# Accumulating transfers for the weight sums of a Strassen scheme in a decoder trunk

### What is the reference?

```python
h = rmsnorm(x, norm_g[l])
proj = jnp.einsum('bsd,de->bse', h, w_in[l])
...
y_a = spatial_gating(a_u, a_v, a_ws[l], a_b[l]) * jax.nn.silu(a_z)
y_b = short_gated_conv(b_bg, b_cg, b_x, b_conv[l]) * jax.nn.silu(b_z)
y_c = dsa_attention(c_q, c_k, c_v, i_q, i_k, i_w, rel_bias, topk) * jax.nn.silu(c_z)
m = (jax.nn.sigmoid(g_a) * (y_a @ p_a[l])
     + jax.nn.sigmoid(g_b) * (y_b @ p_b[l])
     + jax.nn.sigmoid(g_c) * (y_c @ p_c[l]))
x = x + m @ w_o[l]
return rmsnorm(x, final_g)
```

### Which lines change?

The six buffers for blocks on their way in become a ring of four and two set aside, chain and other. The block b11 is loaded into chain and split as P's operand; then a software transfer with accum_op adds b12 to it in place (U's operand), the next one b22 (W's), the next b21 (Z's). In the same way other holds b12 and gets b22 (V's). Each accumulating transfer is issued by GpSimd and waits until the operand before has been split. With sums in place of differences, the signs of the mixed tokens and of the evictions change. The 19 operands of a pair come in another order: Q, U, three plain ones, W, a plain one, V, two plain ones, Z, R, two plain ones, P of the next pair, four plain ones. P, W and V add up in one bank, sum_b, and ScalarE copies the bank out after each of them. The last two evictions of a pair are now ahead of the visits at its last operand.

```diff
@@ -70,14 +70,14 @@
 
 
 OPS = 19
-LOADS = 16
-DEEP = 6
-OP_P, OP_U, OP_W, OP_Q, OP_Z, OP_V, OP_R = 0, 1, 2, 3, 4, 5, 8
-PLAIN = (6, 7, 9, 10, 11, 12, 13, 14, 15, 16, 17, 18)
-LAST_X, FIRST_Y, LAST_Y = 12, 13, 18
-
-
-AFTER = (1, 3, 5, 6, 7, 8, 9, 10, 11, 12, 13, 14, 15, 16, 17, 18)
+LOADS = 14
+OP_Q, OP_U, OP_W, OP_V, OP_Z, OP_R, OP_P = 0, 1, 5, 7, 10, 11, 14
+PLAIN = (2, 3, 4, 6, 8, 9, 12, 13, 15, 16, 17, 18)
+RINGED = (0, 2, 3, 4, 6, 8, 9, 11, 12, 13, 15, 16, 17, 18)
+FIRST_X, LAST_X, FIRST_Y, LAST_Y = 2, 9, 12, 18
+
+
+AFTER = (2, 3, 3, 4, 6, 8, 9, 9, 12, 13, 13, 15, 16, 17, 18, 18)
 
 
...
-            return raw_loaded[slot], 16 * turn
-
-        def raw_of(i):
-
-            slot = load_turn(i)[0]
-            return raw[:, slot] if slot < RING else keep[:, slot - RING, 10 * N:12 * N]
+        def ring_loaded(p, o):
+
+            m = LOADS * p + RINGED.index(o)
+            return raw_loaded[m % RING], 16 * (SUB + m // RING + 1)
 
         def plain_loaded(slot, turn):
 
-            return raw_loaded[slot], 16 * (SUB + PAIRS * LOADS // DEEP + turn)
+            return raw_loaded[slot], 16 * (SUB + PAIRS * LOADS // RING + turn)
+
+        def raw_of(p, o):
+
+            if o in (OP_P, OP_U, OP_W, OP_Z):
+                return chain
+            return other if o == OP_V else raw[:, (LOADS * p + RINGED.index(o)) % RING]
...
+        chain, other = (keep[:, t, 10 * N:12 * N] for t in range(T))
...
+            def load_chain(p):
+
+                if p >= 1:
+                    sp.wait_ge(low_split, number(p - 1, OP_Z) + 1)
+                load_block(chain, p, 0, 0).then_inc(chain_loaded, 16)
+
+            def load_other(p):
+
+                if p >= 1:
+                    sp.wait_ge(low_split, number(p - 1, OP_V) + 1)
+                load_block(other, p, 1, 0).then_inc(other_loaded, 16)
+
             sp.wait_ge(sq_done, 2 * T)
+            load_chain(0)
+            load_other(0)
             for p in range(PAIRS):
-                for i in range(LOADS):
-                    x, k0 = load_place(i)
-                    at = LOADS * p + i
-                    if at >= 2:
-                        sp.wait_ge(low_split, raw_free(at))
-                    slot, _ = load_turn(at)
-                    sp.dma_start(raw_of(at).rearrange("p (k c) -> p k c", k=KS),
-                                 w_in_v[:, k0:k0 + KS, PAIR_COLS[p] + x * N:PAIR_COLS[p] + (x + 1) * N]).then_inc(raw_loaded[slot], 16)
+                for i, o in enumerate(RINGED):
+                    if i == 9 and p + 1 < PAIRS:
+                        load_other(p + 1)
+                    if i == 11 and p + 1 < PAIRS:
+                        load_chain(p + 1)
+                    m = LOADS * p + i
+                    sp.wait_ge(low_split, FIRST - RING + m + 1 if m < RING else
+                               number((m - RING) // LOADS, RINGED[(m - RING) % LOADS]) + 1)
+                    x, k0 = load_place(o)
+                    load_block(raw[:, m % RING], p, x, k0).then_inc(raw_loaded[m % RING], 16)
...
+            def add_block(dst, p, x, k0):
+
+                return pool.dma_start(dst.rearrange("p (k c) -> p k c", k=KS),
+                                      w_in_v[:, k0:k0 + KS, PAIR_COLS[p] + x * N:PAIR_COLS[p] + (x + 1) * N], accum_op=ALU.add)
+
+            def sum_u(p):
+
+                pool.wait_ge(low_split, number(p, OP_P) + 1)
+                add_block(chain, p, 1, 0).then_inc(chain_summed, 16)
+
+            def sum_w(p):
+
+                pool.wait_ge(low_split, number(p, OP_U) + 1)
+                add_block(chain, p, 1, KS).then_inc(chain_summed, 16)
+
+            def sum_z(p):
+
+                pool.wait_ge(low_split, number(p, OP_W) + 1)
+                add_block(chain, p, 0, KS).then_inc(chain_summed, 16)
+
+            def sum_v(p):
+
+                pool.wait_ge(other_loaded, 16 * p + 16)
+                if p == 0:
+                    pool.wait_ge(first_sum, 1)
+                add_block(other, p, 1, KS).then_inc(other_summed, 16)
...
+            sum_v(0)
+            sum_w(0)
             for c in range(KW):
+                if c % 2 == 0:
+                    sum_z(c // 2)
                 pool.wait_ge(iq_turned, c + 1)
                 spill(iq_b, iq_away, iq_spilled)
                 pool.wait_ge(iq_spilled, 64 * c + 64)
                 if c >= 1:
                     pool.wait_ge(index_done, c)
                 fetch(iq_x, iq_away, iq_landed)
+                if c % 2 == 0:
+                    sum_v(c // 2 + 1)
+                    sum_u(c // 2 + 1)
+                else:
+                    sum_w(c // 2 + 1)
+            sum_z(4)
 
...
+            sum_v(5)
+            sum_u(5)
+            sum_w(5)
+            sum_z(5)
+            sum_v(6)
+            sum_u(6)
+            sum_w(6)
+            sum_z(6)
...
+                act.wait_ge(*plain_loaded(g % RING, turn))
+                act.copy(wh[:, slot], raw[:, g % RING]).then_inc(high_split, 1)
 
             def split_pair(p, o):
 
-                n = FIRST + OPS * p + o
+                n = number(p, o)
                 act.wait_ge(sub_used, n - RING + 1)
-                first = LOADS * p
-                if o in (OP_U, OP_W, OP_Z, OP_V):
-                    act.wait_ge(sums_ready, 4 * p + 1 + (OP_U, OP_W, OP_Z, OP_V).index(o))
-                    src = raw_of(first + (1 if o == OP_V else 0))
+                if o == OP_P:
+                    act.wait_ge(chain_loaded, 16 * p + 16)
+                elif o == OP_U and p == 0:
+                    act.wait_ge(first_sum, 1)
+                elif o in (OP_U, OP_W, OP_Z):
+                    act.wait_ge(chain_summed, 16 * (3 * p + (OP_U, OP_W, OP_Z).index(o)))
+                elif o == OP_V:
+                    act.wait_ge(other_summed, 16 * p + 16)
                 else:
-                    at = first + load_of(o)
-                    act.wait_ge(*loaded(at))
-                    src = raw_of(at)
-                act.copy(wh[:, n % RING], src).then_inc(high_split, 1)
-
-            def split_next(p, o):
-
-                if o + RING < OPS:
-                    split_pair(p, o + RING)
...
@@ -754,19 +844,34 @@
                 if 15 <= cc < 22 and g == 4:
                     exponents(cc - 15)
 
+            def keep_product(p):
+
+                if p == 4:
+                    act.wait_ge(iq_turned, HEADS)
+                if PAIR_COLS[p] == A_Z:
+                    act.wait_ge(gate_step, 1)
+                act.wait_ge(sub_used, number(p, OP_P) + 1)
+                act.copy(pair_out(p, 0, 0), sum_b).then_inc(kept_b, 1)
+
+            split_next(FIRST + RING)
+            keep_product(0)
             for p in range(PAIRS):
-                for o in range(OPS):
+                for o in pair_order(p):
+                    n = number(p + 1 if o == OP_P else p, o)
+                    if o == OP_P:
+                        split_next(n + RING)
+                        keep_product(p + 1)
+                        continue
+                    split_next(n + RING)
+                    if o == OP_W:
+                        act.copy(pair_out(p, 1, 0), sum_b).then_inc(kept_b, 1)
+                    elif o == OP_V:
+                        if PAIR_COLS[p] == G_C + 2 * N:
+                            act.wait_ge(qk_spilled, 64 * HEADS)
+                            act.wait_ge(logit_done, HEADS)
+                        act.copy(pair_out(p, 0, 1), sum_b).then_inc(kept_b, 1)
                     for x, g in visits_at(o):
                         visit(2 * p + x, g)
-                    if o == LAST_X:
-                        act.wait_ge(tile0_done, CH2 + 2 * p + 1)
-                        act.wait_ge(part_ready, 3 * p + 2)
-                        act.copy(pair_out(p, 0, 0), sum_a).then_inc(evac[0], 1)
-                    split_next(p, o)
-                    if o == OP_P:
-                        if PAIR_COLS[p] == A_Z:
-                            act.wait_ge(gate_step, 1)
-                        act.copy(pair_out(p, 0, 0), sum_a).then_inc(kept_a, 1)
...
             def split_pair(p, o):
 
-                n = FIRST + OPS * p + o
-                first = LOADS * p
+                n = number(p, o)
                 dve.wait_ge(high_split, n + 1)
-                src = raw_of(first + (0 if o in (OP_U, OP_W, OP_Z) else 1 if o == OP_V else load_of(o)))
-                dve.tensor_tensor(wl[:, n % RING], src, wh[:, n % RING].bitcast(F32), ALU.subtract).then_inc(low_split, 1)
-                b11, b12, b22, b21 = (raw_of(first + i) for i in range(4))
-                if o == OP_P:
-                    dve.wait_ge(*loaded(first + 1))
+                dve.tensor_tensor(wl[:, n % RING], raw_of(p, o), wh[:, n % RING].bitcast(F32), ALU.subtract).then_inc(low_split, 1)
+                if o == OP_P and p == 0:
-                    dve.wait_ge(*loaded(first + 3))
-                    dve.wait_ge(low_split, n + 1)
-                    dve.tensor_tensor(b11, b21, b11, ALU.subtract).then_inc(sums_ready, 1)
```

(161 more changed lines are left out.)

51 lines of the change are left out of this document (20 added, 31 removed).

### What does the profiler show before the change?

One profiled execution on the slowest core, in us unless ns is written; L12 is line 12 of the kernel. 1 busy time (PEld: TensorE's weight loads), 2 busy tenths in 40 slices (PEclk: granted clock), 3 DMA queues, 4 the chain that ended last, 5 costly groups with the idle time before them and its releaser, 6 DMA issues.

```text
span 1089.0 us, 12591 instructions
## 1 busy us (share of the span) xinstructions
PE 1036.7 (95%) x4636; PEld 855.5 (79%) x4636; DVE 785.2 (72%) x979; ACT 526.4 (48%) x617; POOL 192.3 (18%) x276
## 2 busy tenths in 40 slices
PE   9998999999988989989899998989999999999997
PEld 7898878787767878778787877878887888888886
DVE  6468776868687786868789697877566566666455
ACT  6535544444454444546444453544345544544444
POOL 0101111111110026123232231123412001111003
PEclk9999999999999999999999999999999999999999
DMA  8767738374553837558494865748877567778663
GB/s 323 245 173 216 245 98 277 102 265 149 180 191 119 272 96 251 170 185 271 128 305 146 274 205 192 235 134 279 260 232 228 190 197 230 234 223 288 225 192 138
DMA packets 113785, 227.56 MB, mean 209 GB/s; under 512 B 9992, under 2 KB 16160, under 8 KB 113344
## 3 DMA queue, kind: packets, MB, share of 16 engines
q1 hardware_dynamic: 103680, 202.54, 57.7%
q0 software_dynamic: 9904, 23.75, 7.4%
q10 hardware_dynamic: 144, 0.52, 0.1%
HBM read 213.66 MB, written 13.12 MB: 208 GB/s over the span
## 4 chain that ended last, share of the span: by engine, by line
PE 75%; DVE 14%; ACT 5%; issue 2%; DMA 2%; POOL 1%; SPq 0%; DVEq 0%; ACTq 0%; POOLq 0%
PE psum L1515 14%; PE psum L1516 14%; PE psum L1517 14%; PE psum L1379 10%; PE psum L1381 10%; PE psum L1380 10%; DVE wl L878 5%; ACT wh L602 4%; DVE raw L887 1%; DVE raw L883 1%; DVE raw L891 1%; DMA early<-started 1%; DVE keep L1029 1%; DVE keep L887 1%; DVE keep L883 1%
## 5 line engine op out<-in xcount | busy, mean ns | idle before, releaser
L1515 PE MATMUL psum<-wh,hh 128*128 128x512 f32 x756 | 298.7, 395 | 4.7 <-DVE wl L878 4.7
L1516 PE MATMUL psum<-wl,hh 128*128 128x512 f32 x756 | 295.0, 390 | 0.0
L1517 PE MATMUL psum<-wh,hl 128*128 128x512 f32 x756 | 294.9, 390 | 0.0
L602 ACT CAST wh<-raw 128x1024 fp32r<-128x1024 f32 x175 | 183.1, 1052 | 221.7 <-PE psum L1517 131.9
L878 DVE TENSOR_TENSOR wl<-raw,wh 128x1024 fp32r<-128x1024 f32 x175 | 213.7, 1225 | 88.9 <-ACT wh L602 87.8
L866 DVE TENSOR_TENSOR wl<-raw,wh 128x1024 fp32r<-128x1024 f32 (+1 forms) x144 | 169.6, 1179 | 135.2 <-ACT wh L588 107.0
L588 ACT CAST wh<-raw 128x1024 fp32r<-128x1024 f32 x108 | 113.9, 1055 | 147.5 <-PE psum L1381 146.0
L1515 PEld LDWEIGHTS psum<-wh,hh 128*128 128x128 f32 x756 | 142.5, 188 | 37.3 <-DVE wl L878 5.4
L1517 PEld LDWEIGHTS psum<-wh,hl 128*128 128x128 f32 x756 | 142.3, 188 | 29.9
L1516 PEld LDWEIGHTS psum<-wl,hh 128*128 128x128 f32 x756 | 142.5, 188 | 29.4
L602 ACT CAST wh<-keep 128x1024 fp32r<-128x1024 f32 x91 | 95.1, 1051 | 116.7 <-PE psum L1517 70.4
(11 more groups left out here) (226 smaller groups left out, 1067.7 us busy)
## 6 DMA issues: line engine op xcount, KB each, us to landing
raw<-w_in SPq DMA_DIRECT2D x188, 512.0 KB, 5.1
keep<-w_in SPq DMA_DIRECT2D x76, 512.0 KB, 5.0
raw<-w_o SPq DMA_DIRECT2D x32, 512.0 KB, 4.3
raw<-w_in SPq DMA_DIRECT2D x24, 368.0 KB, 3.3
raw<-p_c SPq DMA_DIRECT2D x16, 512.0 KB, 3.8
raw<-p_a SPq DMA_DIRECT2D x16, 512.0 KB, 4.2
raw<-p_b SPq DMA_DIRECT2D x16, 512.0 KB, 5.0
early<-started SPq DMA_DIRECT2D x6, 768.0 KB, 11.2
```

Of the source, the lines that this page charges most:

```text
L602: act.copy(wh[:, n % RING], src).then_inc(high_split, 1)
L1515: pe.matmul(dst, high[j], w_h[:, j], start=start and j == 0, stop=False, skip_group_check=True)
L1516: pe.matmul(dst, high[j], w_l[:, j], start=False, stop=False, skip_group_check=True)
L1517: mm = pe.matmul(dst, low[j], w_h[:, j], start=False, stop=stop and j == KS - 1, skip_group_check=True)
```

### What were the times without the change?

| | |
|---|---|
| median of 3 runs | 1090.52 us |
| the profiled execution | 1090.73 us |
| its span | 1089.0 us |
| granted TensorE clock, share of full speed | 0.986 |
| PE busy | 1036.7 us (95%), 4636 matmuls |
| DVE busy | 785.2 us (72%) |
| ACT busy | 526.4 us (48%) |
| POOL busy | 192.3 us (18%) |
| read from device memory | 213.66 MB |

### What was predicted before the run?

The prediction took TensorE to bound the pair stage; of 34.2 us of waits at pair changes some 5 would stay, so 1090.5 - 29 = 1061. It predicted 1062 us, between 1050 and 1096.

### What happened to the run time?

New time over old: 0.9566, so faster.

The changed kernel takes 1043.51 us (median of 4 runs, 1042.21 to 1043.92); the kernel before, run beside it, 1091.17 us. The ratio is 0.9566, 95% interval 0.9541 to 0.9591: 47.7 us less, where 29 were forecast.

A forecast was written before the change was run, and what follows sets the result against it.

The forecast's parts named there:

- TensorE bounds the pair stage: Pair stage: TensorE is the limit, 1036.7 us for 4636 matmuls of 0.224 us each, their number kept by the change.
- its waits at pair changes are what can be won: Start of a pair: U waits for VectorE's last eviction of sum_c, 34.2 us over 13 pair changes, 2.6 us each.
- some 5 us of the waits would stay: Pair changes: most of the 34.2 us of TensorE's waits go, leaving some 5 us.
- 34.2 less 5, so 29 us: Whole kernel: the gain is the waits expected to go at pair changes, 1090.5 - 29 = 1061 us.
- Q between the last product and U would help: Pair change: Q, in the long evicted sum_a, runs before U, so the eviction of sum_c ends under Q.
- VectorE would be relieved by 68 us: VectorE: all but one of 56 sums leave it, 55 x 1.23 = 68 us.
- ScalarE's added copies: ScalarE: one more copy per pair, 14 of 0.59 us, in a queue with idle time, so off the path.
- order and placement matter beside the sums: End of a pair: the two last evictions move ahead of the step's other work, and Q comes before U.
- The price of the transfers: DMA engines: 56 software transfers, 29 MB more, add 8% of their time at plain cost, twice that if accumulation reads its target.
- 8 to 14 us were counted between two splits: Chain of operands: 8 to 14 us between splits, ring included, so a 512 KB software transfer landing after 6.6 us should fit.
- The fear that accumulations would sit in GpSimd's queue behind waits of the branches: GpSimd's queue: late accumulations stall ScalarE and empty the ring; 3 us more lost per pair than won, 1130 us; slower 0.21.

### Why was the prediction wrong?

The main cause of the gain is that VectorE's queue is now clear when the eviction comes that the next pair's product U waits for (the step that empties the bank sum_c). In the kernel before, weight sums and splits stood ahead of it at the end of every pair, and TensorE waited 34.2 us for it. The change clears the queue twice over. The sums leave VectorE: with the sums done for 2 of 1024 columns and nothing else changed in the kernel before, it took 1037.1 instead of 1091.9 us, and those waits fell to 0.5 us. And the order is new, with the operands that need sums spread over the pair and the last evictions moved forward: with the low splits of four operands made twice in the changed kernel, which puts 60.7 us of VectorE's work back, it took 1060.2 us, and those waits were 2.4 us. So of the 47.7 us of gain 16.7 hang on VectorE being rid of the work, once the order is new, while in the old order the missing sums alone bring more than the whole. The place is what counts: with only the two sums that stand directly ahead of the eviction made small the kernel before took 1052.1 us, and with 46.3 us of VectorE's work put directly ahead of the eviction in the changed kernel it took 1101.3 instead of 1043.5 us (one execution).

- That TensorE bounds the pair stage, and that its waits at pair changes are what can be won, was right: the 4636 matmuls stayed, and the waits for the eviction went from 34.2 us to none.
- That some 5 us of the waits would stay was too much: none stayed at the pair changes. But the changed kernel loses 7.0 us in a new wait elsewhere, which the forecast did not have.
- The step that failed is the size of the gain, "34.2 less 5, so 29 us", which gave 1062 us. It priced a wait at its own length and put what follows the wait at nothing. After a wait of 2.37 us in the kernel before, TensorE ran over 3 us at half clock; six of its 13 waits at pair changes are followed by such a stretch, 1.7 us lost at each. In the change, 33.6 us less outside matmuls came with 14.0 us less of PE busy time, about 10 of them clock (0.986 to 0.995). With 38.2 us of such waits put back into the changed kernel, the span rose by 58.1 us: 40.5 us outside matmuls and 17.6 us of slower matmuls, as the mean granted clock fell from 0.995 to 0.979. The 34.2 us of waits and the 10.2 us of clock behind them make 44.4 us; at the measured 1.42 us for each of the 34.2 it would be 48.6. Such a sum, not 29, was the one to make. The clock was there to be read before the change: PE busy 1036.7 us for matmuls that need about 1021.5 us at full clock, by the granted clock of 0.986 (15.2 us less). The Trainium skill, "TensorE: Matmul & The Clock Gate", section "Terms", prices time at a reduced clock by one minus the ratio, a half at half clock; the trace agrees, with 3 to 4 matmuls in a microsecond instead of 6 behind that wait. The Trainium skill, on the same page in the section "HAM oscillation — how this bites in real kernels", tells of waits for transfers after which the matmuls start at the reduced clock; the trace agrees for six of the 13 waits for the eviction and not for the other seven.
- That Q between the last product and U would help was a misreading: P stood in that place before, and TensorE waited behind it all the same.
- That VectorE would be relieved by 68 us came out (69.2), in part by luck: the sum left out the 14 evictions of 0.68 us that went over to ScalarE with the copies, 9.5 us, and slower splits (1246 for 1225 ns on the ring's blocks) took some of it back. ScalarE's added copies were right (6.2 us for an estimate of 8.3) and off the path.
- That order and placement matter beside the sums was half right. Moving only the eviction ahead of one split and one sum gave 21.4 us, and the waits for splits rose from 4.7 to 17.5 us. With the sums' time put back into the new order (60.7 us of VectorE), the kernel took 1060.2 us: 16.7 / 60.7 = 0.28 us of time for each microsecond of VectorE, against 54.9 / 57.2 = 0.96 for all four sums in the old order. For work directly ahead of the eviction it was 39.6 / 30.2 = 1.31 in the old order and 57.8 / 46.3 = 1.25 in the new; for the other two sums of the old order, once those two were small, 15.3 / 27.0 = 0.57. Where VectorE's time stands counts for more than how much it is.
- The price of the transfers: twice a plain load's share was right. The software queue went from 7.4% of 1089.0 us for 23.75 MB to 24.4% of 1041.4 us for 52.59 MB, so 173 us for 28.8 MB or 6.0 us per MB, if the other software transfers cost what they did before, against 59.3% of 1041.4 us for 202.54 MB or 3.05 us per MB of the hardware queue. There are 55 of them, not 56: VectorE still makes the first sum. They land after 7.6 us (5.7 to 10.7), where 8 to 14 us were counted between two splits. ScalarE still waits for 15 of them, 24.6 us, but behind the ring of four operands nothing of it reaches TensorE: its waits for splits of the pair stage are 0.4 us in all. With one other transfer moved, the kernel with all of them took 1035.7 us.
- The fear that accumulations would sit in GpSimd's queue behind waits of the branches came true the other way round: a branch's transfer sat behind an accumulation, and TensorE waited 7.0 us for it. Moving that transfer ahead gave 7.8 us.

Not settled: why half clock follows some waits and not others of the same length, and some 1.5 us of the 47.6 us of span (neither time outside matmuls, nor clock, nor the last matmul ahead of a wait, which counts as busy 0.16 us longer than in an unbroken run). Not tried: accumulating transfers in the old order, and the new order with real sums on VectorE; the work put back is as long as the sums but is a repeated split.

### What carries over to other kernels?

Where a bottleneck engine waits, price the wait with what follows it: read the granted clock and the start-to-start times of the instructions behind the wait, and add them to the wait itself. When such a wait ends with an eviction, look at what the evicting engine has in its queue ahead of it, and move or remove that work first; the same work elsewhere cost between a fifth and a half of that here. Transfers added to a queue that an engine serves in order delay whatever stands behind them, so look there for the new waits.

### What was unexpected of the hardware?

A wait of TensorE costs more than its length, and not always the same: the clock is halved for a stretch after some waits and not after others. After the 2.37 us wait at the first pair change it was, after the one of the same 2.37 us at the second it was not. Over all, a microsecond outside matmuls cost 1.42 us of span in the change. An accumulating transfer of 512 KB used the DMA engines twice as long per byte as a plain load (6.0 against 3.05 us per MB) and held GpSimd for 1.2 us to issue, where the plain transfer of a_ws, 512 KB too, took 0.57 us in the kernel before (and 1.09 us right behind an accumulation in the changed one); its rows are 4 KB and those of w_in 2 KB, so this does not price the accumulation alone. Other software transfers landed later beside the accumulations: that of a_ws after 8.4 instead of 3.5 us, and the stores of 64 KB to qk_away after 6.5 instead of 4.2 us.
